# Scan stage of a hybrid attention and S5 layer: order of the sums, the clamp and the fractions, and a third PSUM bank

**Trace summary.** The page is one execution under the profiler, slowest core; times in us unless marked ns, Lnnn a source line. Parts: engine busy times, 40 slices in busy tenths (PEclk is TensorE's granted clock), DMA queues, the critical chain, the costliest instruction groups (busy, mean ns, idle before and its releaser), DMA issues.

```text
span 3550.3 us, 30014 instructions
## 1 busy us (share of the span) xinstructions
PE 3176.2 (89%) x11303; PEld 2012.6 (57%) x11303; DVE 2393.8 (67%) x3630; ACT 384.5 (11%) x835; POOL 1325.0 (37%) x1002
## 2 busy tenths in 40 slices
PE   6999999779976995899999999999898998999990
PEld 3433333557555884558888888888443433434440
DVE  7339999657654498778999944444555567565669
ACT  2212333122220000100000000000000000000000
POOL 0026666210000132322277788885322233332322
PEclk9999999989988997999999999999999999999995
DMA  9431011684456876999999999999999999999995
GB/s 397 187 142 48 30 42 48 231 279 172 173 227 252 339 285 249 381 422 413 383 359 362 374 367 386 379 369 388 419 417 420 416 419 413 419 417 419 419 422 216
DMA packets 180383, 1108.92 MB, mean 312 GB/s; under 512 B 52448, under 2 KB 53136, under 8 KB 62096
## 3 DMA queue, kind: packets, MB, share of 16 engines
q0 software_dynamic: 119872, 574.80, 42.1%
q1 hardware_dynamic: 60368, 532.21, 37.8%
HBM read 1069.00 MB, written 37.93 MB: 312 GB/s over the span
## 4 chain that ended last, share of the span: by engine, by line
DMA 31%; DVE 18%; POOL 9%; PE 8%; issue 4%; ACT 0%; SPq 0%; DVEq 0%; POOLq 0%
DMA region_b<-in_expert_v,picks 18%; PE ps L1433 6%; POOL gmat L1606 6%; DMA region_b<-in_expert_u,picks 5%; DVE region_b L1792 4%; DMA resid<-in_expert_v,picks 4%; DVE area L1809 3%; DMA wring<-in_expert_v,picks 3%; POOL region_b L1599 2%; PE ps L1465 2%; DVE small L1669 1%; DVE kc L1792 1%; DVE area L1792 1%; DMA wring<-in_w_out 1%; DVE wring L1792 1%
## 5 line engine op out<-in xcount | busy, mean ns | idle before, releaser
L1487 PE MATMUL ps<-area,wring 128*128 128x256 f32 x4096 | 884.3, 379 | 0.6 <-ACT resid L1538 0.6
L1487 PEld LDWEIGHTS ps<-area,wring 128*128 128x128 f32 x4096 | 778.2, 190 | 106.5 <-ACT resid L1538 0.8
L1809 DVE SCALAR_TENSOR_TENSOR area<-region_b,small,area 128x2048 f32<-128x2048 f32 x168 | 394.9, 2351 | 280.8 <-DMA region_b<-in_expert_v,picks 278.0
L1499 PE MATMUL ps<-wring 128*128 128x512 f32 x1024 | 450.9, 603 | 38.8 <-DVE wring L1840 29.8
L1499 PE MATMUL ps<-wring,area 128*128 128x512 f32 x1024 | 447.3, 599 | 26.0 <-DVE area L1840 26.0
L1599 POOL DMA_INDIRECT region_b<-in_expert_u,picks x165 | 185.3, 1123 | 687.9 <-DVE picks L1753 387.8
L1606 POOL DMA_INDIRECT gmat<-small,picks x256 | 404.6, 1580 | 78.1 <-issue 78.1
L1792 DVE CUSTOM_DVE_ANT_0 region_b<-region_b,ps 128x2048 f32<-128x2048 f32 x133 | 302.9, 2286 | 144.8 <-DMA region_b<-in_expert_u,picks 144.4
L1599 POOL DMA_INDIRECT region_b<-in_expert_v,picks x170 | 214.6, 1262 | 466.0 <-DVE area L1809 451.6
L1499 PEld LDWEIGHTS ps<-wring 128*128 128x128 f32 x1024 | 197.7, 194 | 291.4 <-issue 248.1
L1499 PEld LDWEIGHTS ps<-wring,area 128*128 128x128 f32 x1024 | 196.5, 192 | 276.7 <-issue 245.7
(11 more groups left out here) (308 smaller groups left out, 3463.4 us busy)
## 6 DMA issues: line engine op xcount, KB each, us to landing
wring<-in_expert_ut SPq DMA_DIRECT2D x128, 1024.0 KB, 8.4
wring<-in_expert_v SPq DMA_DIRECT2D x128, 1024.0 KB, 9.1
region_b<-in_w_ada SPq DMA_DIRECT2D x35, 2048.0 KB, 8.3
wring<-in_w_in SPq DMA_DIRECT2D x16, 2048.0 KB, 7.8
wring<-in_w_out SPq DMA_DIRECT2D x16, 2048.0 KB, 12.1
wring<-in_w_qp SPq DMA_DIRECT2D x16, 2048.0 KB, 11.5
wring<-in_w_ada SPq DMA_DIRECT2D x13, 2048.0 KB, 17.5
gmat<-zero POOLq DMA_DIRECT2D x16, 1024.0 KB, 18.9
```

Source lines behind the costliest of these rows:

```text
L1487: mm = pe.matmul(ps[:, 4 + a % 4, 0:DT], w[:, k, :], h2T_rest[:, k, P:3 * P], start=(k == 0), stop=(k == KD - 1))
L1499: mm = pe.matmul(ps[:, n, :], piece[q % KEEP][:, j, P * (n // 4):P * (n // 4 + 1)], stream[i % NSTREAM][:, 512 * (n % 4):512 * (n % 4 + 1) ...
L1809: ins = dve.scalar_tensor_tensor(a, gather_buf[b], coef[:, s:s + 1], a, ALU.mult, ALU.add)
```

**Starting point.**

| what | value |
|---|---|
| time, median of 3 | 3550.87 us (3545.75 to 3554.09) |
| profiled execution | 3552.12 us, span 3550.3 us |
| busy over the span | TensorE 89%, VectorE 67%, GpSimd 37%, ScalarE 11% |
| window 400 to 500 us (scan stage) | TensorE 94.41, VectorE 91.80, GpSimd 68.16, ScalarE 31.56 us busy; DMA share 0.12 |
| granted TensorE clock in 300:400, 400:500, 500:600 | 0.97, 0.93, 0.97 |
| first and last start of GpSimd's first sum (L799, 32 of them) | 240.6 and 632.1 us |
| VectorE, of one: L817, L859, L860, L874 | 0.82, 0.69, 0.68, 0.74 us |
| ScalarE, of one: rounding L751, L753; sine L758 | 0.71, 0.63; 0.63 us |
| TensorE, of a step: L680 (u in), L691 (state out), L706 (pair swap, odd tiles) | 1.95, 1.90, 1.02 us |

**Task.**

```python
h = _layernorm(x) * (1.0 + sc1) + sh1
q, k, v, u = jnp.split(h @ w_in[l], [ATTN_WIDTH, 2 * ATTN_WIDTH, 3 * ATTN_WIDTH], axis=-1)
q = _rope(q, positions); k = _rope(k, positions)
...
# _s5: 64 groups x 64 complex states
bu_re = jnp.einsum('bsgp,gnp->bsgn', uf, bbar_re)
bu_im = jnp.einsum('bsgp,gnp->bsgn', uf, bbar_im)
_, _, h_re, h_im = lax.associative_scan(_complex_affine_combine, (a_re, a_im, bu_re, bu_im), axis=1)
y = einsum(h_re, c_re) - einsum(h_im, c_im) + d_skip * uf
...
# then dilated attention, output projection, LayerNorm, and PEER:
# top-16 of 16384 single-neuron experts per head and token, gathered from HBM
```

**Patch.** GpSimd forms the sums of step i+1 between the two products and the rotation back of step i, and it now does the clamp of the fraction, three steps ahead. VectorE computes the fraction of step i+2 in front of scan i instead of behind the products of step i+1, and ScalarE swaps its two jobs of a step accordingly. Query and key tiles use three PSUM banks (5, 6, 7) instead of two; bank 7 held sums of the adaLN rows, which VectorE now adds into their place before. A few semaphores are merged.

```diff
                     def project_qk(m, half):
                         w = panel(pe, where["qkv", m // 2])
-                        if half == 0 and m >= 2:
-                            pe.wait_ge(roped, m - 1)
+                        if half == 0 and m >= 3:
+                            pe.wait_ge(roped, m - 2)
+                        if half == 0 and m == 2:
+                            pe.wait_ge(bank_free, 1)
                         for k in range(8 * half, 8 * half + 8):
-                            mm = pe.matmul(ps[:, 5 + m % 2, :], w[:, k, P * (m % 2):P * (m % 2) + P], hT[:, k, :],
+                            mm = pe.matmul(ps[:, 5 + m % 3, :], w[:, k, P * (m % 2):P * (m % 2) + P], hT[:, k, :],
...
                     for i in range(ST):        # ScalarE
+                        if i + 2 < ST:
+                            whole_turns(i + 2)
                         if i + 1 < ST:
                             sine_cosine(i + 1)
-                        if i + 2 < ST:
-                            whole_turns(i + 2)
                         if i % 2:
                             m = i // 2
                             act.wait_ge(z_ps, m + 1)
...
                 @block.gpsimd
-                    for i in range(ST):
+                    def clamp(i):
+                        w = work[i % 2]
+                        pool.wait_ge(frac_raw, i + 1)
+                        pool.tensor_scalar(w[1], w[1], HALF_TURN, -HALF_TURN, ALU.min, ALU.max).then_inc(frac, 1)
+
+                    def sums(i):
                         w = work[i % 2]
                         pool.wait_ge(rot_in, 4 * (i + 1))
                         pool.tensor_tensor(w[4], w[4], w[5], ALU.add).then_inc(summed, 1)
                         pool.tensor_tensor(w[6], w[6], w[7], ALU.subtract).then_inc(summed, 1)
+                    clamp(0)
+                    clamp(1)
+                    sums(0)
+                    clamp(2)
+                    for i in range(ST):
+                        w = work[i % 2]
                         pool.wait_ge(rot_out, 2 * (i + 1))
                         pool.tensor_tensor(w[4], w[2], w[4], ALU.mult).then_inc(rot_pool, 1)
                         pool.tensor_tensor(w[6], w[3], w[6], ALU.mult).then_inc(rot_pool, 1)
+                        if i + 1 < ST:
+                            sums(i + 1)
                         pool.tensor_tensor(w[5], w[5], w[7], ALU.subtract).then_inc(state, 1)
                         pool.wait_ge(rot_pool, 2 * (i + 1))
                         pool.tensor_tensor(w[4], w[4], w[6], ALU.add).then_inc(state, 1)
+                        if i + 3 < ST:
+                            clamp(i + 3)
...
                     def fraction(i):           # VectorE
...
-                        v(dve.scalar_tensor_tensor(w[1], times, fl[:, i:i + 1], w[1], ALU.mult, ALU.add))
-                        dve.tensor_scalar(w[1], w[1], HALF_TURN, -HALF_TURN, ALU.min, ALU.max).then_inc(frac, 1)
+                        dve.scalar_tensor_tensor(w[1], times, fl[:, i:i + 1], w[1], ALU.mult, ALU.add).then_inc(frac_raw, 1)
...
                     for i in range(ST):
+                        if i + 2 < ST:
+                            fraction(i + 2)
                         scan(i)
                         rotate_out(i)
                         if i % 4 == 0 and i >= 4:
                             add_skip(i // 4 - 1)
                         if i + 1 < ST:
                             rotate_in(i + 1)
-                        if i + 2 < ST:
-                            fraction(i + 2)
                         if i % 2 == 1 and i >= 3:
                             rotary(i // 2 - 1)
```

More of the change, by code:

```diff
@@ L211, in ada_columns @@
                 mm = pe.matmul(ps[:, 7, 2 * n + c2:2 * n + c2 + 1], w[:, 0, c2 * P:(c2 + 1) * P], ones[:, 0:1],
-                               start=(n == SUMMED and c2 == 0), stop=True, skip_group_check=True)
+                               start=(n in (SUMMED, ASIDE[0]) and c2 == 0), stop=True, skip_group_check=True)
             mm.then_inc(aside_used if n in ASIDE else panel_used, 1)
@@ L270, in hybrid_layer @@
             const_in = sem1("const_in")
-            mask_in = sem1("mask_in")
             x_in = sem1("x_in")
@@ L283, in hybrid_layer @@
             rows_T = sem1("rows_T")
-            rows_c = sem1("rows_copied")
-            silu_e = sem1("silu_exp")
+            rows_c = sem1("silu_steps")
             silu_d = sem1("silu_done")
@@ L347, in _ @@
                     load_panels(sp, 7, 9)
-                    sp.dma_start(kc[:, K_MASK:K_SWAP], consts[:, K_MASK:K_SWAP]).then_inc(mask_in, 16)
+                    sp.dma_start(kc[:, K_MASK:K_SWAP], consts[:, K_MASK:K_SWAP]).then_inc(const_in, 16)
                     load_panels(sp, 9, first["u"] + RING)
@@ L359, in _ @@
                     act.wait_ge(rows_c, 1)
-                    act.activation(csig, cT, ACT.Exp, scale=-1.0).then_inc(silu_e, 1)
+                    act.activation(csig, cT, ACT.Exp, scale=-1.0).then_inc(rows_c, 1)
                     def copy_row(g):
@@ L444, in _ @@
                         ins.then_inc(ldt_wide, 1)
-                    dve.wait_ge(silu_e, 1)
+                    dve.wait_ge(rows_c, 2)
                     v(dve.tensor_scalar(csig, csig, 1.0, None, ALU.add))
@@ L601, in _ @@
                     finish_pair(7)
-                    pe.wait_ge(mask_in, 16)
+                    pe.wait_ge(const_in, 48)
+                    pe.wait_ge(bt_ev, 16)
         kT = resid[:, 0:2, :].rearrange("p a (m t) -> p (a m) t", t=T)
@@ L626, in hybrid_layer @@
             rot_in = sem2("bu_rotated")
+            frac_raw = sem2("fraction_unclamped")
+            bank_free = sem2("ada_bank_read")
             summed = sem2("rotated_summed")
@@ L705, in turn_pairs @@
                         pe.wait_ge(raw_ok, m + 1)
-                        pe.matmul(ps[:, 5 + m % 2, :], swap, raw[m % 2], start=True, stop=True).then_inc(swap_ps, 1)
+                        pe.matmul(ps[:, 5 + m % 3, :], swap, raw[m % 2], start=True, stop=True).then_inc(swap_ps, 1)
                     pe.wait_ge(u_ok, SC)
@@ L785, in _ @@
                                 act.wait_ge(swap_ps, m - 1)
-                            act.copy(raw[m % 2], ps[:, 5 + m % 2, :]).then_inc(raw_ok, 1)
+                            act.copy(raw[m % 2], ps[:, 5 + m % 3, :]).then_inc(raw_ok, 1)
                     for t in range(TT):
@@ L837, in _ @@
                         ada_sums(dve, v, n)
+                    dve.wait_ge(panel_used, where["ada", 19] + 1)
+                    dve.tensor_tensor(modT[:, 32:40], modT[:, 32:40], ps[:, 7, 32:40], ALU.add).then_inc(bank_free, 1)
                     def rotate_in(i):
@@ L868, in rotary @@
                         dve.wait_ge(swap_ps, m + 1)
-                        v(dve.tensor_tensor(dst, ps[:, 5 + m % 2, :], sinT, ALU.mult))
+                        v(dve.tensor_tensor(dst, ps[:, 5 + m % 3, :], sinT, ALU.mult))
                         dve.tensor_tensor(dst, prod, dst, ALU.add).then_inc(roped, 1)
@@ L944, in hybrid_layer @@
             keys_ps = sem4("keysT_in_psum")
-            keys_ok = sem4("keysT_copied")
             N = HEADS * TT
@@ L1135, in _ @@
                         act.wait_ge(keys_ps, n + 1)
-                        act.copy(keysT[:, n, :], ps[:, 3 + n, 0:NK]).then_inc(keys_ok, 1)
+                        act.copy(keysT[:, n, :], ps[:, 3 + n, 0:NK])
                     for m in range(8):
@@ L1184, in _ @@
                     dve.wait_ge(aside_used, 20)
-                    v(dve.tensor_tensor(modT[:, 32:80], modT[:, 32:80], ps[:, 7, 32:80], ALU.add))
+                    v(dve.tensor_tensor(modT[:, 40:80], modT[:, 40:80], ps[:, 7, 40:80], ALU.add))
                     v(dve.tensor_scalar(modT[:, 32:48], modT[:, 32:48], 1.0, None, ALU.add))
```

**Effect.** Slower: a run takes 1.0% more time than it did.

The changed kernel took 3585.23 us (median of 4 runs, 3580.55 to 3594.83) against 3548.57 us of the kernel before (median of 4 runs, 3545.75 to 3554.09); the ratio is 1.0102, 95% interval 1.0088 to 1.0116. Ratios are estimated from all runs and can differ a little from the quotient of the medians. The kernel before was timed again beside the experiments, at 3552.73 us for Experiments 1 to 4 and 3549.78 us for 5 and 6, and each ratio is taken to that. The profiled execution took 3587.95 us, with a span of 3586.2 us, 35.9 us longer than before. The window from 250 to 640 us lies within the scan stage in both kernels.

A forecast was written before the change was run, and what follows sets the result against it. The prediction took a new loop of waits through ScalarE, VectorE, GpSimd and TensorE to bound the scan stage: 25.8 us a pair against 25.26, some 14 pairs making +8 us, so 3558 us, range 3535 to 3585.

The forecast's parts named there:

- The new loop: Scan stage: copy, rounding, fraction, scans, products, GpSimd's sums and rotation back, output product, half projection close in 25.8 us a pair.
- the term for TensorE's clock: Scan stage: a slow clock after TensorE's idle could add up to 1.5 us in some pairs, outside the 25.8 us.
- The sum: Scan stage: the times once round added up, 25.8 us a pair against 25.26; some 14 pairs make +8 us.
- The two waits that end: Scan stage: TensorE's 1.83 us for a rotary write and VectorE's 2.40 us for GpSimd's sums both end.
- about 21 us of work a pair: Scan stage: VectorE falls from 23.4 to about 21 us a pair, as the clamp (1.38 us) leaves it.
- The way to the other side: Scan stage: GpSimd's four operations unslowed, handoffs overlapping, about 24 us a pair, kernel about 3533 us; chance of faster 0.26.

The follow-up runs named there:

- Experiments 1 to 4: Changed kernel with, in turn: rounding ahead of copy, 3555.29 us; three filler products on TensorE, 3564.56; rotation back ahead of sums, 3556.07; fraction back behind products, 3685.14.
- 5 and 6: Changed kernel with fraction back behind the products and GpSimd's clamp moved with it, 3568.07 us; kernel before with the third PSUM bank alone, 3550.52 us.

**Why the direction was right and the size was not.**

The prediction was 3558 us, slower by 8 us, with a range of 3535 to 3585 us and a chance of one half for slower; the kernel took 3585.23 us, just above the upper end of that range, and its profiled span grew by 36 us. The main cause is a loop of waits through four engines, run at half of TensorE's clock behind an idle stretch in every round. Point by point:

- **The new loop was forecast and is the main cause of the loss.** Each odd step ScalarE copies TensorE's finished tile and only then rounds the turns for a fraction that now stands ahead of the next scan; TensorE reaches that tile only behind an output product whose state GpSimd finishes after the next sums. VectorE waited 63.5 us for the rounding in 14 pairs of steps. With the rounding alone put ahead of the copy, the kernel took 3555.29 us (1.001 of before), and with the rotation back alone put ahead of the sums 3556.07 us (1.001). Each cut takes away some 30 of the 36 us.

- **The step that failed was the term for TensorE's clock.** The sum had the loop at 25.8 us a pair and allowed up to 1.5 us in some pairs for a slow clock, outside the sum. The pair measured 27.88 us. With three unused products filling TensorE's idle time it measured 26.06 us, close to the sum, and the kernel 3564.56 us. So the clock is 1.8 us of the 2.1 us that the sum lacked in each pair. TensorE stood idle 3.2 to 3.6 us a pair. Behind that the granted clock read 0.50 to 0.53 of full speed in each of 14 pairs, the 1.2 GHz level, and the output product there took 3.2 to 3.6 us instead of 1.9; in two pairs the half projection took 8.3 instead of 7.1 us as well. Against the pair of before as measured, 25.45 and not 25.26 us, the sum was worth some 5 us and not 8. The trace of before had such output products in some pairs only. This is one, with the granted clock of its stretch:

```profile
543.72 3.45 PE L691 MATMUL ps<-region_b,area 128*32 128x512 f32 x4 [0.83 <-POOL region_b L807]
543.70:546.80 3.10, 3.08 (x4) 0.50 1.01 433
```

  There, of 11 output products behind an idle stretch of 0.8 to 1.0 us, 6 took 2.7 to 3.6 us and 5 took 1.9, and pairs with and without a slow one took 25.4 us alike. The new loop has its longest idle time right in front of two of its own parts, and all its pairs pay. The Trainium skill, "TensorE: Matmul & The Clock Gate", section "HAM oscillation — how this bites in real kernels", describes such a loop, in which a wait in each round returns the array to its low clock and each round starts cold. By that rule all pairs pay and not some, and the trace agrees: all 14 output products behind the idle stretch of 3.2 to 3.6 us were slow, and with the idle time filled all 13 had 1.00 granted.

- **The start was left out.** The sum counted some 14 equal pairs. The first output product waited 10.49 us for its state, 5.84 us before:

```profile
259.00 3.62 PE L692 MATMUL ps<-region_b,area 128*32 128x512 f32 x4 [10.49 <-POOL region_b L823]
252.71 3.62 PE L691 MATMUL ps<-region_b,area 128*32 128x512 f32 x4 [5.84 <-POOL region_b L807]
```

  Most of that growth comes from the sums of the next step, which now stand ahead of the state: with the rotation back put ahead of them it was 7.14 us. The second tile's copy came 11.1 us later than before. Some of it was regained behind the last pairs.

- **The two waits that end were named rightly, but only one bound anything.** They are TensorE's for the rotary and VectorE's for GpSimd's sums. The third bank alone on the kernel before gave 3550.52 against 3549.78 us (ratio 0.9998): TensorE's wait of 1.83 us for the rotary was beside the path. VectorE's wait for the sums did fall, from 34.7 to 16.2 us in the scan stage.

- **VectorE was to fall to about 21 us of work a pair.** In the changed kernel it was busy for 292.60 of 390 us, which is 20.9 us of a pair of 27.88. The forecast figure came out, but partly by luck: the scans got slower and other operations faster, since they now met GpSimd less often. VectorE did not bind there. With the loop cut at the rounding it was busy 358.82 of 390 us, 24 us of a pair of 26.03: the freed clamp was eaten by scans of 2.09 us each, 1.21 before, with GpSimd's rotation back now beside them. With the rotation back put ahead of the sums the scans took 1.40 us. By these rows that is where the expected gain went once the loop is open. In the changed kernel the slowed scans (1.84 us on average) are not what costs the time: they got slower in the run that got the time back.

- **The way to the other side**, a loop closing in 24 us at 3533 us, did not come. It needed GpSimd's sums and rotation back to run at their uncontended times. These four operations took 6.7 us from 530.28 to 537.02, within the 6.0 to 6.8 us of the sum.

What stays open is whether a kernel with the loop cut and the scans free of GpSimd at once would be faster than before; it was not tried.

**What to carry to other kernels.**

When work is moved ahead on one engine, ask what its input stands behind on the engine that makes it. Here ScalarE's program order (copy, then rounding) tied VectorE to TensorE, and the rounding put one step earlier, ahead of the copy, undid nearly all of it (3585.23 to 3555.29 us). Sum such a loop edge by edge, and where TensorE idles inside it, count the products behind the idle stretch at the half clock if earlier idle stretches of the same trace left it even in some cases: here it came in about half of the cases behind 0.8 to 1.0 us of idle time, and in all behind 3.2 to 3.6 us. When a fraction, a clamp or the like moves on one engine, move its partner on the in-order engine too: one wait in the wrong place cost 117 us here (3685.14 against 3568.07 us).

**What the runs showed of the hardware.**

- Two scans of 128x512 took 2.34 us with GpSimd idle and 4.40 us beside its rotation back, and GpSimd's last addition took 2.18 instead of 1.26 us in the same place. Both engines lose, about 2.1 and 0.9 us. Starting 0.07 us after a GpSimd operation of 1.26 us, the scan seems to wait it out, and the next GpSimd operation then waits for the scan. The Trainium skill, "SBUF — State Buffer", section "SBUF: two separate sides", says that a VectorE operation with two SBUF inputs and a GpSimd operation that reads SBUF hold a shared port pair in turn, each for its whole instruction. The rows agree within a few tenths. By that rule the first scan waits 1.2 us for the end of GpSimd's first operation and the second one 1.0 us for the end of the next; with 2.34 us of two scans that makes an estimate of 4.5, for 4.40 measured.
- The clamp took 1.38 us on VectorE beside GpSimd. On GpSimd it took 0.61 us alone and 1.46 to 1.52 us beside VectorE's scans. VectorE's products with one operand in PSUM took 0.68 us each (0.676 to 0.690 over 128 of them), with GpSimd busy beside them or idle.
- TensorE doing 39 more products in the stage, all in its idle time, made the kernel 21 us faster (medians of 3585.23 and 3564.56 us). The clock granted in the output product went from 0.50 to 0.53 in each of 14 pairs to 1.00 in each of 13.
- In the kernel before, five idle stretches of 1.83 us on TensorE were each followed by a half projection at the full clock (7.10 us, 1.00 granted), and one of 0.83 us by an output product at 0.50. So the length of the last idle stretch alone does not tell the clock behind it.
